# Summing the next weights behind the low parts, and evicting the fourth product first

### What is the reference?

```python
up = rmsnorm(x, g_ffn_pre) @ ffn_w_up          # (1056 x 1024) @ (1024 x 5632)
ext = jnp.concatenate([conv_hist, up], axis=1)
c = ffn_conv_b
for j in range(CONV_W):                        # CONV_W = 3
    c = c + ext[:, j: j + T] * ffn_conv_w[j]
act = jax.nn.gelu(c[..., :D_FF], approximate=True) * c[..., D_FF:]
x = x + rmsnorm(act @ ffn_w_down, g_ffn_post)
```

### What was edited?

GpSimd's sums for step f + 1 waited for low parts of step f that had read the same buffers; they now start only when the low parts of x11 and x12 of step f + 1 (places 7 and 8) are done, except in step 0. On DVE, `c21`, the eviction of the step's fifth operand place (the fourth numbered product), moves ahead of the low part of place 7.

```diff
--- before.py
+++ after.py
@@ -1032,7 +1032,8 @@
             def sums(f):
 
                 x11, x12, x21, x22 = (tw_stage[a][:, h * HK:(h + 1) * HK, :] for a in range(2) for h in range(2))
-                pool.wait_ge(w_lo, f * 7 + (U0 - 1))
+                if not isinstance(f, int) or f:
+                    pool.wait_ge(w_lo, f * 7 + (U0 + 2))
                 pool.wait_ge(wq_in[1][0], f * 16 + (WQ0[1] + 16))
                 pool.wait_ge(wq_in[1][1], f * 16 + (WQ0[1] + 16))
                 pool.tensor_tensor(ws_sum[0][:, :, :], x21, x22, ALU.add).then_inc(w_sum, 1)
@@ -1040,7 +1041,6 @@
                 pool.wait_ge(w_sum, f * 4 + (U0 + 1))
                 pool.tensor_tensor(ws_sum[1][:, :, :], ws_sum[0][:, :, :], x11, ALU.subtract).then_inc(w_sum, 1)
                 pool.tensor_tensor(ws_sum[2][:, :, :], x11, x21, ALU.subtract).then_inc(w_sum, 1)
-                pool.wait_ge(w_lo, f * 7 + U0)
                 pool.wait_ge(wq_in[0][1], f * 16 + (WQ0[0] + 16))
                 pool.wait_ge(w_sum, f * 4 + (U0 + 2))
                 pool.tensor_tensor(ws_sum[3][:, :, :], x12, ws_sum[1][:, :, :], ALU.subtract).then_inc(w_sum, 1)
@@ -2666,9 +2666,9 @@
                 with_p7(f)
                 if pair and pair[1]:
                     row_sums(pair[0])
+                c21(f)
                 if not last and not first:
                     low_weights(f * 7 + 7, (7 * r + 7) % 4, tw_stage[0][:, 0:HK, :])
-                c21(f)
                 if not last:
                     low_weights(f * 7 + 8, (7 * r + 8) % 4, tw_stage[0][:, HK:KC, :])
                 else:
```

### What does the profiler show before the change?

One profiled execution on the slowest core, in us unless ns is written; L12 is line 12 of the kernel. 1 busy time (PEld: TensorE's weight loads), 2 busy tenths in 40 slices (PEclk: granted clock), 3 DMA queues, 4 the chain that ended last, 5 costly groups with the idle time before them and its releaser, 6 DMA issues.

```text
span 1478.3 us, 25391 instructions
## 1 busy us (share of the span) xinstructions
PE 1446.8 (98%) x9396; PEld 1337.7 (90%) x9396; DVE 1003.6 (68%) x1587; ACT 584.9 (40%) x1067; POOL 475.8 (32%) x405
## 2 busy tenths in 40 slices
PE   7999999999999999999999999999999999999998
PEld 6889999999999999988879999999999998777786
DVE  6566474566687652256678888888888888556587
ACT  7234133233333341134454344344434435334353
POOL 1123225241386647304423424433442441000000
PEclk9999999999999999999999999999999999999999
DMA  8234456452243447725426667666763326875562
GB/s 273 63 96 146 130 158 197 145 184 72 86 149 118 136 155 274 267 79 176 176 83 222 224 211 243 217 219 212 264 228 121 109 67 212 305 265 173 166 220 101
DMA packets 159880, 256.58 MB, mean 174 GB/s; under 512 B 18115, under 2 KB 112065, under 8 KB 157487
## 3 DMA queue, kind: packets, MB, share of 16 engines
q1 hardware_dynamic: 146023, 209.74, 44.5%
q0 software_dynamic: 13488, 45.15, 7.8%
q10 hardware_dynamic: 288, 0.59, 0.1%
HBM read 202.23 MB, written 97.41 MB: 203 GB/s over the span
## 4 chain that ended last, share of the span: by engine, by line
PE 89%; DVE 5%; ACT 2%; issue 2%; DMA 1%; POOL 0%; SPq 0%; DVEq 0%; ACTq 0%; POOLq 0%
PE PS L1448 28%; PE PS L1276 17%; PE PS L1517 13%; PE PS L1171 9%; PE PS L1404 6%; PE PS L1152 5%; PE PS L1228 2%; PE PS L1200 1%; PE PS L1525 1%; PE PS L1214 1%; PE PS L1376 1%; PE PS L1133 1%; PE PS L1184 1%; PE PS L1124 1%; DVE h_lo L2503 0%
## 5 line engine op out<-in xcount | busy, mean ns | idle before, releaser
L1448 PE MATMUL PS<-h_lo,wr_hi 128*128 128x264 f32 x1056 | 216.0, 284 | 0.0
L1448 PEld LDWEIGHTS PS<-h_lo,wr_hi 128*128 128x128 f32 x1056 | 164.3, 188 | 0.0
L1448 PE MATMUL PS<-h_hi,wr_hi 128*128 128x264 f32 x704 | 147.3, 290 | 7.8 <-DVE cext L2566 6.7
L1448 PE MATMUL PS<-t_hi,wr_hi 128*128 128x264 f32 x704 | 149.4, 290 | 2.7 <-issue 2.7
L1448 PE MATMUL PS<-t_hi,wr_lo 128*128 128x264 f32 x704 | 145.4, 284 | 0.0
L2540 DVE TENSOR_TENSOR down_lo<-down_stage,down_hi 128x1024 fp32r<-128x1024 f32 x77 | 92.6, 1223 | 63.4 <-ACT down_hi L1930 62.9
L1930 ACT ACTIVATE down_hi<-down_stage 128x1024 fp32r<-128x1024 f32 x77 | 81.1, 1059 | 111.9 <-PE PS L1525 72.4
L1448 PEld LDWEIGHTS PS<-h_hi,wr_hi 128*128 128x128 f32 x704 | 109.0, 189 | 13.8 <-DVE wr_lo L2486 7.7
L1517 PE MATMUL PS<-down_hi 128*128 128x512 f32 x308 | 120.7, 392 | 0.1
L1517 PE MATMUL PS<-down_lo,down_hi 128*128 128x512 f32 x308 | 120.6, 391 | 0.0
L1517 PE MATMUL PS<-down_hi,down_lo 128*128 128x512 f32 x308 | 120.4, 391 | 0.0
(11 more groups left out here) (350 smaller groups left out, 3673.0 us busy)
## 6 DMA issues: line engine op xcount, KB each, us to landing
tw_stage<-in_ffn_w_up SPq DMA_DIRECT2D x88, 256.0 KB, 4.7
out_k_s<-in_cache_k_w SPq DMA_DIRECT2D x8, 2044.0 KB
out_v_s<-in_cache_v_w SPq DMA_DIRECT2D x8, 2044.0 KB
qb<-zs SPq DMA_DIRECT2D x24, 512.0 KB, 5.3
acts<-cact POOLq DMA_DIRECT2D x22, 528.0 KB, 10.1
w_pair<-in_ffn_w_down SPq DMA_DIRECT2D x22, 512.0 KB, 4.7
wsum<-w_pair POOLq DMA_DIRECT2D x22, 512.0 KB, 5.1
asum<-row_sum POOLq DMA_DIRECT2D x11, 1024.0 KB, 6.0
```

Of the source, the lines that this page charges most:

```text
L1448: last = pe.matmul(PS[:, bank + b, 0:BH], w[slot][:, k, :], x[:, k, b * BH:(b + 1) * BH], start=(k == 0 and j == 0), stop=(k == HK - 1 and ...
```

### How fast was the old version?

| | |
|---|---|
| median of 3 runs | 1479.74 us (1479.66 to 1479.76) |
| profiled execution, its time / its span | 1480.35 us / 1478.3 us |
| granted TensorE clock, mean share of full speed | 0.999 |
| busy TensorE / DVE / ACT / GpSimd | 1446.8 / 1003.6 / 584.9 / 475.8 us |
| share of the chain that ended last: TensorE / DVE / ACT | 89% / 5% / 2% |

### Faster or slower?

The edit cost 2.9% of the run time.

The changed kernel took 1523.01 us (median of 4 runs, 1521.74 to 1523.27) against 1479.70 us before: a ratio of 1.0289 with a 95% interval of 1.0276 to 1.0301, 43.3 us slower. The profiled execution took 1521.74 us, its span is 1519.8 us.

What follows compares the result with a forecast made beforehand. TensorE sets the pace in the up projection, about 21.5 us a step over 20 steps. Late start 18 us less 5.6 is 12 us; with 16 us of turns, 28 us slower: 1508 us, range 1487 to 1516 us.

Steps and rivals of the forecast that it cites:

- the direction: Whole kernel: slower by over 0.2%, chance 0.82; within 0.2%, 0.08; faster by over 0.2%, 0.1.
- the stops: TensorE in the up projection's 20 loop steps: 18 us from the late convolution, 16 us from engines taking turns, less 5.6 us.
- the chain: Late second sum delays ACT's convolution; no slack up to TensorE's second product: about 0.9 us a step, 18 us in all.
- the turns: DVE's near tap and GpSimd's fourth sum take turns: the tap starts about 0.8 us later each step, 16 us in all.
- the 5.6 us: TensorE's 10 stops for the fourth product's eviction, one every second step, removed by moving that eviction ahead of the low part.

### Why was the prediction wrong: the direction and the stops held, the clock had no term?

**The main cause.** The change holds GpSimd's sums of the next weights until the second low part is done. ACT's convolution stands behind a copy of the second sum, so it starts late, and then the fourth sum runs beside the SBUF-only operations of DVE that lead to TensorE's second product. TensorE stops there in every step, for about 1.46 or 2.13 us in turn, 36 us over the 20 loop steps, and behind 8 of the 11 longer stops, the last step's among them, its granted clock was at half for about 3 us. Two runs take the loss of 43.3 us apart. With the fourth sum held back behind the near tap, the kernel took 1491.0 us: the late start of the convolution alone costs 11.3 us, net of the stops of before that are gone. With the stops as late as they were, but filled with useless matmuls, it took 1509.2 us: the clock is 13.8 us (11.8 us by TensorE's busy time in the profiled execution). Between the two lie 1509.2 - 1491.0 = 18.2 us, the fourth sum beside DVE. Holding that sum back saves the clock's part as well, 32.0 us in all, since none of the stops that remain in the loop steps is followed by half speed.

**What held: the chain.** The prediction said that ACT's convolution would start late by about 0.9 us, and that nothing behind it had slack. It put that start 4.35 us behind the end of ACT's copies of the quarters; in the changed kernel it is 4.36 us. The run with the fourth sum held back shows the term by itself: stops of 0.76 us in the steps without row sums, where the kernel before had none, and of 1.01 us in those with them, where it had 0.58 us at the last product. 11.3 us were measured against a forecast of 12 us.

**What held: the turns.** It said that DVE's near tap and GpSimd's fourth sum would take turns, for 16 us. The near tap took 2.03 us beside the sum and 1.33 us without it. In the steps with row sums it was the last row sum, 1.77 us in place of 0.68 us, that took the delay, which the prediction had not named. The runs put 18.2 us on the turns. The Trainium skill's page "SBUF — State Buffer", section "SBUF: two separate sides", says that a DVE instruction with two SBUF inputs and a GpSimd instruction that reads SBUF exclude each other for the whole instruction; the traces agree, with 1.77 against 0.68 us, and with the evictions from PSUM, which take 0.71 us beside GpSimd's first sum and 0.70 or 0.71 us without.

**The step that failed: no term for the clock.** The prediction's sum took TensorE's matmuls at a fixed speed: 18 + 16 us of stops, less 5.6 us, is 28 us. The stops came out right, 36 us against 34 us. But the busy time of the same 9396 matmuls rose by 11.8 us, from 1446.8 to 1458.6 us. The granted clock stood at 0.50 behind 8 of the new stops, all of 2 us and more. The prediction gave 1508 us; the run in which the stops were filled, so that the clock stayed up, took 1509.2 us. The prediction had the time of a kernel whose clock doesn't react to its stops. That the two agree to about 1 us is in part luck: the late start cost 0.7 us less than forecast and the turns 2.2 us more, with the delay on another operation in every second step. The kernel before gave no sign of the clock: its longest stop in the loop steps was 0.58 us, its clock was 0.999, and in its profile full speed followed even the one longer stop, of 2.35 us in the first step.

**A smaller step that failed: why the 5.6 us would go.** The prediction took off 5.6 us of stops behind the fourth product's eviction, because the eviction moves ahead of the low part. The earlier eviction alone won nothing (1480.5 against 1479.7 us): the stop of 0.58 us at the last product became one of 0.87 us at the second, as both hang on the second low part, which GpSimd's third sum holds up. With the later sums alone, and the eviction back in its old place, the 5.6 us were gone all the same. So the amount was right in the sum, but the later sums alone are enough to take these stops away, and the move alone wins no time. What the move does win is something else: where the sums are late, the eviction no longer stands between the two low parts. Without the move the stops are 50.1 us in place of 38.1 us, and the kernel took 1529.9 us in place of 1523.0 us.

**What stays open.** Which of the longer stops brings the clock down is not settled, and length alone doesn't decide it. In the changed kernel it was 8 of 11. With the later sums alone, where the stops are longer, half speed followed 8 of 21 in the profiled execution: 4 of the 9 of 2.73 us, 2 of the 10 of 2.05 to 2.08 us, and both of the others (2.21 and 2.65 us). Every kernel here has a stop of 2.34 to 2.37 us in the first step; half speed followed it in four of the six profiles. That the time of the kernel with the later sums alone missed the range expected of it, though its stops grew as forecast, fits this; its three faster executions are known by their mean clock alone.

### What carries over to other kernels?

When an engine off the critical path is held back, follow what its late result holds up further down in another engine's program: here one copy on ACT kept a convolution waiting until 973.38 us whose own input had been there since 971.89 us. Then look at what the late work newly runs beside. And when a forecast adds stops of about 2 us to a TensorE that had none, give the clock a term of its own: here it was a third of the loss, and filling the stops with useless matmuls both showed it and won it back.

### What had not been expected of the hardware

Stops of 2.05 to 2.24 us in an otherwise full TensorE were followed by matmuls at a granted clock of 0.50 in 8 of 11 cases, and stops of 1.45 to 1.47 us in none of 10. In a kernel with longer stops, only 4 of the 9 of 2.73 us were followed by it. 12 matmuls (1.5 us) in each stop, which left 0.77 us idle in every second step, kept the clock at full speed in all loop steps.
